# Adding layer 0's position bias on VectorE, in PSUM, where TensorE added it with identity matmuls

### What does this kernel compute?

```python
    q2 = q.reshape(B, H, Q, 2, DK_A)
    k2 = k.reshape(B, H, K, 2, DK_A)
    s = jnp.einsum('bhqmd,bhkmd->mbhqk', q2, k2).astype(jnp.float32) * (DK_A ** -0.5)
    s = s + t5_bias(qpos, kpos, table)[None, None]
    mask = (kpos[None, :] // CHUNK) <= (qpos[:, None] // CHUNK)
    s = jnp.where(mask, s, NEG)
    p = jax.nn.softmax(s, axis=-1)
    a = p[0] - lam * p[1]
    return jnp.einsum('bhqk,bhkd->bhqd', a.astype(v.dtype), v)
```

### What was edited?

The bias tile is kept whole, in two buffers that take turns by head, and is no longer split. GpSimd only writes the mask into it. VectorE adds it onto the last columns of each map's scores in PSUM, before it takes the maxima. The bias matmuls are gone.

```diff
-        bias_raw = place(S0 + 9344, [P, 256])
-        bias_hi = place(S0 + 9600, [P, 256], F32R)
-        bias_lo = place(S0 + 9856, [P, 256], F32R)
+        bias = [place(S0 + 9344 + 256 * s, [P, 256]) for s in range(2)]
...
                 if h:
-                    sp.wait_ge(bias_split, h)
-                sp.dma_start(bias_raw, skewed(rel_dram, h)).then_inc(bias_loaded, 16)
+                    sp.wait_ge(bias_masked, h)
+                if h >= 2:
+                    sp.wait_ge(max_done, 18 * (h - 1))
+                sp.dma_start(bias[h % 2], skewed(rel_dram, h)).then_inc(bias_loaded, 16)
...
-            def split_bias(h):
+            def mask_bias(h):
 
                 pool.wait_ge(bias_loaded, 16 * (h + 1))
-                pool.memset(bias_raw[0:64, 192:256], NEG).then_inc(bias_masked, 1)
-                pool.wait_ge(bias_masked, h + 1)
-                if h:
-                    pool.wait_ge(s_done, 18 * h)
-                pool.tensor_tensor(bias_hi, bias_raw, zero.broadcast_to([P, 256]), ALU.add).then_inc(bias_round, 1)
-                pool.wait_ge(bias_round, h + 1)
-                pool.tensor_tensor(bias_lo, bias_raw, bias_hi.bitcast(F32), ALU.subtract).then_inc(bias_split, 1)
+                pool.memset(bias[h % 2][0:64, 192:256], NEG).then_inc(bias_masked, 1)
...
-                if t == 0:
-                    pe.wait_ge(bias_split, h + 1)
...
-                            pe.matmul(psf[:, 1024 * m + c0:1024 * m + c1], q[rows, a:b], k[rows, kc:kc + c1 - c0],
-                                      start=term == 0, stop=False, skip_group_check=True)
-                first, o = max(0, width - (256 if t < 8 else 192)), 256 - width
-                for m in range(2):
-                    for c0, c1, _, _, _ in pieces:
-                        b0 = max(c0, first)
-                        if b0 < c1:
-                            for part in (bias_hi, bias_lo):
-                                last = pe.matmul(psf[:, 1024 * m + b0:1024 * m + c1], ident_r[:, :], part[:, b0 + o:c1 + o],
-                                                 start=False, stop=part is bias_lo, skip_group_check=True)
-                    last.then_inc(s_done, 1)
+                            mm = pe.matmul(psf[:, 1024 * m + c0:1024 * m + c1], q[rows, a:b], k[rows, kc:kc + c1 - c0],
+                                           start=term == 0, stop=term == 2, skip_group_check=True)
+                            if c1 == width and term == 2:
+                                mm.then_inc(s_done, 1)
...
+            def biased(n, m):
+
+                h, t = divmod(n, 9)
+                width = 128 * (t + 1) if t < 8 else PAST + TS
+                w = min(width, 256 if t < 8 else 192)
+                if t == 0 and m == 0:
+                    dve.wait_ge(bias_masked, h + 1)
+                dve.wait_ge(s_done, 2 * n + m + 1)
+                last = psf[:, 1024 * m + width - w:1024 * m + width]
+                dve.tensor_tensor(last, last, bias[h % 2][:, 256 - w:256], ALU.add).then_inc(bias_added, 1)
+
             def maximum_a(n, m):
...
-                dve.wait_ge(s_done, 2 * n + m + 1)
+                dve.wait_ge(bias_added, 2 * n + m + 1)
...
                 if n < TILES_A:
+                    biased(n, 0)
+                    biased(n, 1)
                     maximum_a(n, 0)
                     maximum_a(n, 1)
                     difference(n)
```

More of the change, by code:

```diff
@@ L370, in program @@
         kc_loaded, kc_high, kc_low, vc_loaded = sem("kc_loaded"), sem("kc_high"), sem("kc_low"), sem("vc_loaded")
-        bias_loaded, bias_masked, bias_round, bias_split = sem("bias_loaded"), sem("bias_masked"), sem("bias_round"), sem("bias_split")
+        bias_loaded, bias_masked, bias_added = sem("bias_loaded"), sem("bias_masked"), sem("bias_added")
         k_stored, v_stored = [sem(f"k_stored{s}") for s in range(3)], [sem(f"v_stored{s}") for s in range(3)]
@@ L797, in _ @@
                 split_qkv(kind, 0)
-            split_bias(0)
+            mask_bias(0)
             keys_rest(0, 0)
@@ L813, in _ @@
                 if h < HA - 1 and t == 8:
-                    split_bias(h + 1)
+                    mask_bias(h + 1)
             split(0)
```

### Where does the old version spend its time?

One profiled execution on the slowest core, in us unless ns is written; L12 is line 12 of the kernel. 1 busy time (PEld: TensorE's weight loads), 2 busy tenths in 40 slices (PEclk: granted clock), 3 DMA queues, 4 the chain that ended last, 5 costly groups with the idle time before them and its releaser, 6 DMA issues.

```text
span 3308.5 us, 50403 instructions
## 1 busy us (share of the span) xinstructions
PE 3105.7 (94%) x19213; PEld 2978.8 (90%) x19213; DVE 1989.9 (60%) x3097; ACT 1123.2 (34%) x2368; POOL 994.4 (30%) x601
## 2 busy tenths in 40 slices
PE   6999999798999999999987999989899999999997
PEld 4998899697999999999976888879799999999997
DVE  6555554426666666557776677762666656656775
ACT  4455554403222222222431566650322222222242
POOL 2222222131222222212333787763122222222231
PEclk7999999899999999999998999999999999999998
DMA  3122221311111111111103211131111111111111
GB/s 119 55 62 67 63 66 56 130 48 33 45 46 45 46 43 46 41 45 52 43 16 102 62 55 54 53 122 45 33 45 45 40 45 45 46 46 45 52 40 60
DMA packets 248174, 182.21 MB, mean 55 GB/s; under 512 B 26949, under 2 KB 227605, under 8 KB 247829
## 3 DMA queue, kind: packets, MB, share of 16 engines
q1 hardware_dynamic: 232952, 163.53, 16.2%
q10 hardware_dynamic: 15004, 15.54, 1.4%
HBM read 142.54 MB, written 36.50 MB: 54 GB/s over the span
## 4 chain that ended last, share of the span: by engine, by line
PE 80%; DVE 10%; issue 5%; ACT 4%; POOL 1%; DMA 1%; DVEq 0%; ACTq 0%; SPq 0%; POOLq 0%
PE ps L913 22%; PE ps L915 22%; PE ps L914 22%; PE ps L1065 2%; PE ps L1203 2%; PE ps L1092 2%; PE ps L1016 2%; PE ps L999 2%; PE ps L1073 1%; DVE t L1823 1%; DVE t L1950 1%; DVE t L1810 1%; ACT t L1543 1%; DVE t L1794 1%; DVE t L1956 1%
## 5 line engine op out<-in xcount | busy, mean ns | idle before, releaser
L913 PE MATMUL ps<-t,t 128*128 128x384 f32 (+1 forms) x4920 | 1642.7, 334 | 52.1 <-DVE t L1810 12.0
L915 PE MATMUL ps<-t,t 128*128 128x384 f32 (+1 forms) x4920 | 1614.2, 328 | 0.0
L914 PE MATMUL ps<-t,t 128*128 128x384 f32 (+1 forms) x4920 | 1612.5, 328 | 0.0
L913 PEld LDWEIGHTS ps<-t,t 128*128 128x128 f32 x4920 | 930.1, 189 | 91.9 <-DVE t L1810 33.1
L914 PEld LDWEIGHTS ps<-t,t 128*128 128x128 f32 x4920 | 930.5, 189 | 0.2
L915 PEld LDWEIGHTS ps<-t,t 128*128 128x128 f32 x4920 | 929.0, 189 | 0.0
L729 POOL TENSOR_TENSOR t<-t,t 128x1024 fp32r<-128x1024 f32 x181 | 474.0, 2619 | 1261.9 <-ACT t L1593 1258.5
L1784 DVE TENSOR_TENSOR t<-t,ps 128x384 f32<-128x384 f32 x528 | 260.3, 524 | 146.7 <-PE ps L915 144.5
L1593 ACT ACTIVATE t<-t 128x1024 fp32r<-128x1024 f32 x130 | 138.0, 1061 | 413.9 <-PE ps L915 413.9
L2029 DVE TENSOR_SCALAR t<-t 128x2 f32 (+1 forms) x88 | 16.8, 191 | 434.8 <-ACT t L1619 434.8
L1607 ACT ACTIVATE t<-ps 128x384 f32<-128x384 f32 x176 | 86.6, 493 | 498.9 <-PE ps L915 498.9
(11 more groups left out here) (158 smaller groups left out, 3424.0 us busy)
## 6 DMA issues: line engine op xcount, KB each, us to landing
t<-in_w_ffn_in SPq DMA_DIRECT2D x88, 512.0 KB, 3.8
t<-in_w_ffn_out SPq DMA_DIRECT2D x44, 512.0 KB, 3.3
t<-in_w_qkv_a SPq DMA_DIRECT2D x24, 512.0 KB, 3.9
t<-in_w_ple_gate SPq DMA_DIRECT2D x16, 512.0 KB, 3.8
out<-t SPq DMA_DIRECT2D x32, 192.0 KB, 2.1
t<-in_x_prompt ACTq DMA_DIRECT2D x8, 512.0 KB, 7.4
t<-in_w_o_a SPq DMA_DIRECT2D x8, 512.0 KB, 4.1
t<-in_w_q_b SPq DMA_DIRECT2D x8, 512.0 KB, 4.4
```

What stands on the lines that cost most here:

```text
L913: pe.matmul(out, a_hi, b_hi, start=start, stop=False, skip_group_check=True)
L914: pe.matmul(out, a_hi, b_lo, start=False, stop=False, skip_group_check=True)
L915: return pe.matmul(out, a_lo, b_hi, start=False, stop=stop, skip_group_check=True)
```

### What were the times without the change?

| what | value |
|---|---|
| median of 3 runs | 3316.54 us (3312.82 to 3319.61) |
| profiled execution | 3310.26 us, span 3308.5 us |
| PE busy, whole span | 3105.7 us (94%) |
| DVE / ACT / POOL busy | 60% / 34% / 30% |
| PE share of the chain that ended last | 80% |
| mean granted TensorE clock | 0.976 |

### Faster or slower?

The edit hardly moved the run time (-0.42%).

| | before | changed |
|---|---|---|
| median, 6 runs each | 3317.56 us (3312.82 to 3321.95) | 3302.14 us (3297.73 to 3305.34) |
| ratio | | 0.9958, 95% interval 0.9947 to 0.9969 |
| profiled execution | 3310.26 us, span 3308.5 us | 3302.68 us, span 3300.8 us |

The kernel is 15.4 us faster by the medians, 0.42%. The time lies inside the forecast range. It is 4 us above the point, with 80% of the forecast gain.

A forecast was written before the change was run, and what follows sets the result against it. TensorE was taken as the bound, with 53 us gross from its bias matmuls; VectorE's cycle left 2.65 us a head, 21 us for eight heads, less about 2 us at the last tiles: 19 us net, 3298 us, range 3282 to 3312 us.

The forecast's parts named there:

- TensorE set the pace: In one head TensorE is busy 70.05 of 72.00 us, so removing its bias matmuls gives 53 us gross.
- the bias matmuls cost 6.6 us a head: The 44 bias matmuls a head hold TensorE 0.67 us in a wide tile, 1.04 us at t = 4 and 8.
- the slack at t = 3, 4 and 7: VectorE's maxima start 0.35 us later against 0.37 us slack at t = 4, so nearly all of the tile's gain is lost.
- the wait at t = 5: TensorE already waits 1.87 us for VectorE at t = 5, so that tile gets 0.3 us longer.
- At t = 8: The tile t = 8 keeps a gain of 0.9 us a head.
- The step that missed is t = 2, and with it t = 1: Gains kept a head at t = 0 to 2: 0.5, 0.65 and 0.6 us.
- t = 6 was forecast as unchanged: At t = 6 nothing is gained, as its projection starts when GpSimd's split ends, at 333.17 us.
- The price of an addition: A VectorE addition of 256 columns between scores and maxima takes 0.4 us, a pair 0.8 us.
- The sum: The tiles gain 2.65 us a head, 21 us for eight heads; the net is 19 us.
- the path of the last tiles: The last three tiles have no projection and follow VectorE's cycle, which costs about 2 us more.
- The way to slower: VectorE's cycle governs all 72 tiles, each 0.35 us longer: 25 us, 3342 us; chance of slower 0.08.

### Why was the prediction right, and which steps of it missed?

A head has nine tiles: t = 0 to 7 are blocks of 128 queries with 128(t+1) keys, t = 8 is the sample's. What a tile gains or loses is its period, from the start of its scores to the start of the next tile's, in the median over the heads.

**The main cause.** The bias matmuls held TensorE for about 47 us, and the additions that replaced them lengthen another cycle, which was almost as long. With neither matmuls nor additions the kernel took 3283.6 us, 34 us less than the 3317.5 us before. With the additions it takes 3301.9 us beside it, so they take back 18 us. They do so because a cycle through VectorE and ScalarE (scores, additions, maxima, exponentials, difference, copies of transposes, next transposes) was within 0.2 us of TensorE's own time at t = 3, 4 and 7, and already the longer one at t = 5. With the additions put beside the old matmuls the kernel took 3343.9 us, 26 us more than before.

**The slack of 0.2 us comes out of two runs alike.** Counted from the first score matmul (medians, worked out from the starts in the traces), the first maximum starts 0.23 us later in the changed kernel at t = 3, 0.09 us at t = 4 and 0.24 us at t = 7: the pair of additions came in, but the bias matmuls of the first map, which the maximum used to wait for, went out. The tiles changed by +0.06, -0.11 and +0.04 us. With the matmuls kept, the maximum starts 0.67, 0.80 and 0.67 us later, and the tiles are 0.50, 0.60 and 0.48 us longer. In both cases the delay less the change is 0.17 to 0.20 us, which I take for the slack of the kernel before. At t = 5 the delay is 0.23 us and the tile 0.21 us longer, so there was none.

**TensorE set the pace, and the bias matmuls cost 6.6 us a head.** TensorE did set the pace, but this term was too large. The forecast took their length in the chain, 0.67 and 1.04 us a tile. The next matmul starts before the recorded end of the last bias matmul (in the lines of the kernel before at t = 2 below, 303.07 us against 302.49 + 0.74 = 303.23 us). From the first bias matmul to the next matmul it is 0.50 us at t = 0, 0.94 at t = 4, 0.91 at t = 8 and 0.58 at the others, not counting the wait that follows at t = 6. That is 5.8 us a head and 47 us in all, 6 us less than forecast.

**Where 47 us became 34 us without any additions.** In the traces the pipeline of that kernel is 29 us shorter. About 4 us of the 47 are lost at t = 2. Another 8 us are lost at t = 6, where the 0.58 us are not gained and the tile is 0.47 us longer in the median. Both are taken up below. The other tiles each miss 0.01 to 0.17 us, 6 us in all; the cause of these is open.

**What of it survives.** The forecast had two causes of loss, the slack at t = 3, 4 and 7 and the wait at t = 5. At t = 3 and 4 together it left 0.2 us and the trace shows 0.05; at t = 7 it left 0.1 us and the trace shows a loss of 0.04. At t = 5 it added 0.3 us and the trace shows 0.21. At t = 8 it kept 0.9 us, and 0.88 was measured. At t = 4 the near hit is luck: the forecast had the maxima start 0.35 us later (0.09 measured) and read 0.37 us of slack between VectorE's copy and the next transposes (0.20 measured). In the chain of the changed kernel 0.14 us pass between that copy and the transposes though nothing else is waited for, so this part was never slack. The two errors cancel.

**The step that missed is t = 2, and with it t = 1.** The forecast kept 0.6 us at t = 2 and got 0.07 us; at t = 1 it kept 0.65 and got 0.48, at t = 0 0.5 and 0.42. These are not the additions, since the kernel without them has the same periods at all three. At t = 2 the forecast took the time removed from TensorE for time gained, but the matmuls had been covering a wait for a PSUM bank. The timeline of the changed kernel at t = 2 shows part of it: the scores, then the first matmul of the v projection.

```profile
298.73 0.80 PE L1057 MATMUL ps<-t,t 64*128 64x384 f32 x6
...
299.25 0.56 DVE L1930 SCALAR_TENSOR_TENSOR t<-ps,t 128x384 fp32r<-128x384 f32 x1 [1.91 <-ACT t L1491]
...
299.86 0.44 PE L907 MATMUL ps<-t,t 128*128 128x384 f32 x1 [0.34 <-DVE t L1930]
```

All projections go through one PSUM bank. It is free when ScalarE and then VectorE have copied the q projection out, at 299.8 us. TensorE now waits 0.34 us for it. The bias matmuls used to cover that: in the kernel before the copy ended at 302.85 us and the next projection began at 303.07 us.

```profile
302.29 0.56 DVE L1934 SCALAR_TENSOR_TENSOR t<-ps,t 128x384 fp32r<-128x384 f32 x1 [1.91 <-ACT t L1506]
...
302.49 0.74 PE L1073 MATMUL ps<-t,t 128*128 128x256 f32 x4
...
303.07 0.34 PE L913 MATMUL ps<-t,t 128*128 128x384 f32 x1
```

**t = 6 was forecast as unchanged**, because its projection waits for GpSimd's split of the weights, which ended at 333.17 us in the kernel before, and the projection began at 333.23 us. Without a clock drop this holds: 8.82 us with TensorE kept busy, 8.83 before. In the changed kernel as it is the median is 9.65 us, for a reason the forecast lacked. Behind the wait at t = 5, now 2.57 us and 1.87 before, the granted clock fell to 0.50 in six heads of eight, against two, one and three in the three traces of before. With idle time filled by 12 needless matmuls the clock stayed at 1.00 there and the pipeline took 3.9 us less in the trace, though the timed median (3303.6 us) did not fall.

The length of the wait does not settle how often the clock falls. With neither matmuls nor additions the same wait was about 1.9 us, as before (first line: total, times, longest), and the clock fell in six heads too (second line, the scores of t = 6 in head 3, granted clock 0.50):

```profile
PE ps L1010 <- DVE t L1916: 15.3, 8, 1.9
...
317.75:320.35 2.60, 2.60 (x14) 1.88 (x13) 0.00 (x0) 0.66 (x2) 1.93 (x1) 0.50 0.00 0
```

With matmuls and additions both, the wait was 2.5 us and the clock fell in four heads. Why the number differs is open, and so it is not shown that the change itself brought the drops.

The Trainium skill describes such a pattern, a wait between bursts of matmuls after which the next burst starts at the low clock (TensorE: Matmul & The Clock Gate, section "HAM oscillation — how this bites in real kernels"). The scores behind the wait took 2.6 us at the low clock and 1.5 us at full clock, which agrees with it.

**The price of an addition.** Forecast 0.4 us, 0.8 us a pair. The additions (L1861) by form in the changed kernel:

```profile
L1861 DVE TENSOR_TENSOR ps<-ps,t 128x256 f32<-128x256 f32 x106 | 40.4, 427 | 53.0 <-PE ps L1057 53.0
L1861 DVE TENSOR_TENSOR ps<-ps,t 128x192 f32<-128x192 f32 x16 | 5.0, 361 | 5.4 <-PE ps L1057 5.4
L1861 DVE TENSOR_TENSOR ps<-ps,t 128x128 f32<-128x128 f32 x14 | 3.6, 295 | 12.2 <-PE ps L1057 12.1
```

One takes 427 ns, and two in a row 0.75 us in the chain, as they overlap a little. 64 more columns cost 66 ns, so one column costs 1.03 ns. The Trainium skill puts a `tensor_tensor` with any PSUM operand at the 1x mode (VectorE: DVE Perf Modes, section "The perf-mode tier table"). The same table has 2293 ns for 2048 fp32 elements at 1x, by my estimate 1.1 ns an element, and the 1.03 ns here agree with that.

**The sum.** Forecast were 2.65 us a head and 19 us in all. Without clock drops the tiles give 1.66 us a head (71.51 less 69.85 with TensorE kept busy), with them 0.83 us in medians, and the pipeline 8.6 us in the traces. So the traces hold about half of what was forecast, and the path of the last tiles, forecast to cost 2 us, is 1.2 us longer in the means (20.2 us against 19.0 for t = 6 and 7 of the last head, with drops of the clock in both kernels). The timed medians show 15.4 us, nearer to the 19 forecast than the traces are. The traced executions of before are faster than its median and those of the changed kernel slower than theirs, which makes the other 6 to 7 us; the traces do not show where an untraced execution spends them. The mechanism is the forecast's, but that the number came so close is partly luck.

**The way to slower.** The forecast named VectorE's cycle governing all 72 tiles, 3342 us. It governs t = 3, 4, 5 and 7 and the last tiles, and costs nothing at t = 0, 1, 2 and 8, where the period is the same with and without the additions.

### What carries over to other kernels?

An engine that is 97% busy does not make its time the whole price. Before work is moved off it, walk the second-longest cycle tile by tile and write down its slack; here it was about 0.2 us at three tiles where 0.58 to 0.94 us was to be saved, and the moved work went straight into that cycle. Take a span between starts for what an engine would give back, and not the recorded length of its instructions, which can overlap with the next ones. Look also at what the removed work was covering, such as a buffer that another engine was just emptying, since that wait appears even when nothing is added elsewhere.

### What was not expected of the hardware?

The granted clock of TensorE fell to 0.50 after waits of 1.87 us (in two, one and three of eight heads in the traces of before) and of 2.57 us (in six of eight in both traces of the changed kernel). But it fell in six of eight after waits of 1.9 us in the kernel with no bias work, and in four of eight, every second head, after 2.5 us in the one with both. The heads differ between two traces of the same kernel. One such drop lengthened the scores behind it from 1.5 to 2.6 us, and filling the wait with needless matmuls removed the drops in the seven heads where it was done.
